# The first four weight units of a two-block transformer kernel: 512 columns over four feature tiles instead of 256 over eight, with x loaded in eight pieces

**Trace summary.** One profiled execution on the slowest core, in us unless ns is written; L12 is line 12 of the kernel. 1 busy time (PEld: TensorE's weight loads), 2 busy tenths in 40 slices (PEclk: granted clock), 3 DMA queues, 4 the chain that ended last, 5 costly groups with the idle time before them and its releaser, 6 DMA issues.

```text
span 1088.9 us, 15698 instructions
## 1 busy us (share of the span) xinstructions
PE 1063.8 (98%) x6390; PEld 936.3 (86%) x6390; DVE 758.1 (70%) x893; ACT 634.1 (58%) x849; POOL 117.6 (11%) x115
## 2 busy tenths in 40 slices
PE   9999999999999999999998999999999999999997
PEld 8988888887999888888887888888899978888886
DVE  6878777667777788766768856565775658665654
ACT  6756666556566676665566535354577876443432
POOL 0000431220000004652100000000000000000000
PEclk9999999999999999999999999999999999999999
DMA  9835785563444446575542574655173334746451
GB/s 338 328 122 182 253 300 178 179 219 123 171 152 179 155 154 222 205 246 198 188 160 78 197 275 166 210 177 201 71 254 133 117 116 155 251 161 225 160 189 39
DMA packets 31142, 202.21 MB, mean 186 GB/s; under 512 B 3640, under 2 KB 3808, under 8 KB 8544
## 3 DMA queue, kind: packets, MB, share of 16 engines
q1 hardware_dynamic: 28032, 189.16, 49.7%
q0 software_dynamic: 3040, 12.07, 3.4%
HBM read 200.15 MB, written 2.63 MB: 186 GB/s over the span
## 4 chain that ended last, share of the span: by engine, by line
PE 79%; DVE 13%; ACT 3%; issue 3%; POOL 1%; DMA 1%; SPq 0%; DVEq 0%; ACTq 0%; POOLq 0%
PE wk L640 19%; PE wk L670 12%; PE acc L616 8%; PE acc L617 8%; PE acc L618 8%; PE wk L616 4%; PE wk L618 4%; PE wk L617 4%; DVE w_lo L308 4%; PE wk L661 2%; DVE region L1815 1%; PE acc L661 1%; DVE x L1611 1%; DVE region L1627 1%; DVE w_lo L319 1%
## 5 line engine op out<-in xcount | busy, mean ns | idle before, releaser
L308 DVE TENSOR_TENSOR w_lo<-raw,w_hi 128x2048 fp32r<-128x2048 f32 x164 | 375.1, 2291 | 55.3 <-ACT w_hi L297 48.3
L297 ACT ACTIVATE w_hi<-raw 128x2048 fp32r<-128x2048 f32 x173 | 329.5, 1908 | 9.9 <-DMA raw<-ws 7.3
L640 PE MATMUL wk<-a_hl,w_hi 128*128 128x512 f32 x1024 | 243.6, 390 | 0.6 <-DVE region L1805 0.5
L640 PEld LDWEIGHTS wk<-a_hl,w_hi 128*128 128x128 f32 x1024 | 190.5, 188 | 40.0 <-DVE region L1805 1.4
L616 PE MATMUL acc<-w_hi,b_hl 128*128 128x512 f32 x432 | 169.1, 391 | 1.5 <-DVE w_lo L308 1.5
L617 PE MATMUL acc<-w_lo,b_hl 128*128 128x512 f32 x432 | 168.6, 390 | 0.0
L618 PE MATMUL acc<-w_hi,b_hl 128*128 128x512 f32 x432 | 168.1, 389 | 0.0
L670 PEld LDWEIGHTS wk<-a_hl,w_lo 128*128 128x128 f32 x1216 | 155.2, 191 | 5.1
L670 PE MATMUL wk<-a_hl,w_lo 128*128 128x256 f32 x1216 | 158.0, 283 | 0.0
L1496 ACT ACTIVATE region<-wk 128x512 f32<-128x512 f32 x30 | 17.9, 597 | 161.2 <-PE wk L670 161.2
L616 PEld LDWEIGHTS acc<-w_hi,b_hl 128*128 128x128 f32 x432 | 81.3, 188 | 18.0 <-issue 2.3
(11 more groups left out here) (256 smaller groups left out, 1570.0 us busy)
## 6 DMA issues: line engine op xcount, KB each, us to landing
raw<-ws SPq DMA_DIRECT2D x173, 1024.0 KB, 5.0
gain<-gains POOLq DMA_DIRECT2D x13, 512.0 KB, 5.4
raw<-ws SPq DMA_DIRECT2D x8, 256.0 KB, 6.4
region<-rows SPq DMA_DIRECT2D x1, 1664.0 KB, 9.7
lines_dram<-line_dram POOLq DMA_DIRECT2D x1, 1536.0 KB, 8.1
bias<-gains POOLq DMA_DIRECT2D x3, 512.0 KB, 5.1
region<-xT SPq DMA_DIRECT2D x4, 256.0 KB, 5.0
x<-x_rows SPq DMA_DIRECT2D x1, 1024.0 KB, 6.9
```

Source lines behind the costliest of these rows:

```text
L297: act.activation(w_hi[:, u % HIGH, :], raw[:, u % RAW, :], ACT.Copy).then_inc(hi_ready, 1)
L308: dve.tensor_tensor(low_of(u), raw[:, u % RAW, :], w_hi[:, u % HIGH, :].bitcast(F32), ALU.subtract).then_inc(lo_ready, 1)
L640: pe.matmul(banks[:, m, :], wh[:, k, m * P:(m + 1) * P], a_hl[:, k, :, :].rearrange("p e t -> p (e t)"), start=k == 0, stop=False, skip_gr ...
```

**Old kernel.**

| what | value |
|---|---|
| time, median of 3 | 1092.21 us |
| profiled execution: time, span | 1090.83 us, 1088.9 us |
| PE, DVE, ACT busy, share of the span | 98%, 70%, 58% |
| PE busy from 7.12 to 19.92 us (units 0, 1) | 12.18 of 12.80 us |
| PE busy from 21.55 to 33.15 us (units 2, 3) | 11.60 of 11.60 us |
| PE busy from 33.15 to 50.59 us (units 4 to 6) | 17.44 of 17.44 us |
| DVE busy from 33.15 to 50.59 us | 16.61 of 17.44 us |
| step of the chain of a 512-column fp32r matmul (72.26 to 73.19 us) | 0.23 us each |
| DMA, 7.12 to 19.92 us | 382 GB/s |
| gelu of 128x256 on ACT, four in a row at 33.24 us | 1.55 us |

**Reference program.**

```
y = rmsnorm(x, norm_g[0, 0])           # x: 256 x 1024
z = gelu(y @ w_in)                     # w_in: 1024 x 2048
u, v = z[:, :1024], z[:, 1024:]
v = layernorm(v, ln_g, ln_b)           # v is what units 0 to 3 compute
v = per group g: ws[g] @ v + b_s       # mixing along the positions
y = (u * v) @ w_out
```

**Change tried.** Units 0 to 3 are cut another way: each holds four feature tiles and 512 columns, so units 0 and 1 together make one half of the columns, units 2 and 3 the other. x comes in eight pieces, one ahead of each of the eight weight pieces of units 0 and 1. The four squares of ScalarE, which stood between the pieces of unit 1, stand behind all eight pieces. The bias table and the mean move from the boundary of units 1 and 2 to the middle of unit 2. The eight gelus of 256 columns become four of 512, and ScalarE's splits of units 4 and 5 both stand behind the first two.

```diff
@@ sync
             for u in range(PIECED):
                 for c in range(PIECES):
-                    if u == 0:
-                        sp_.dma_start(x_in[:, 2 * c:2 * c + 2, :], xT[:, 2 * c:2 * c + 2, :]).then_inc(x_landed[c], 16)
+                    k = PIECES * u + c
+                    sp_.dma_start(x_in[:, k, :], xT[:, k, :]).then_inc(x_landed[k], 16)
@@ tensor
+            def unit_wide(u, ks):
+                f, half = divmod(u - U_GMLP, 2)
+                if u >= PIECED and ks[0] == 0:
                     pe.wait_ge(lo_ready, u + 1)
+                wh = w_hi[:, u % HIGH, :].rearrange("p (k m) -> p k m", k=PIECES)
+                wl = w_lo[:, u % LOW, :].rearrange("p (k m) -> p k m", k=PIECES)
+                for c in ks:
+                    k = PIECES * half + c
+                    if u < PIECED:
+                        pe.wait_ge(alo_ready, k + 1)
+                        if c < PIECES - 1:
+                            pe.wait_ge(piece_lo, (PIECES - 1) * u + c + 1)
                         else:
                             pe.wait_ge(lo_ready, u + 1)
                     for n in range(2):
+                        t = slice(n * P, (n + 1) * P)
+                        mm = three(acc[:, 2 * f + n, :], a_hi[:, k, t], a_lo[:, k, t], wh[:, c, :], wl[:, c, :],
+                                   k == 0, k == DT - 1)
+                if ks[-1] == PIECES - 1:
+                    mm.then_inc(unit_done, 1)
...
-            for q in range(4):
-                unit_token(U_GMLP + q, q, after=J_START if q == 0 else None, res=acc)
-                if q == 1:
-                    line_by_position()
-                    start_mean()
+            unit_wide(U_GMLP, range(PIECES))
+            unit_wide(U_GMLP + 1, range(PIECES))
+            unit_wide(U_GMLP + 2, range(0, 2))
+            line_by_position()
+            start_mean()
+            unit_wide(U_GMLP + 2, range(2, PIECES))
+            unit_wide(U_GMLP + 3, range(PIECES))
@@ scalar
                 for j in range(DT):
-                    act.wait_ge(x_landed[j // 2], 16)
+                    act.wait_ge(x_landed[j], 16)
                     hi_of(a_hi[:, j, :], x_in[:, j, :], ahi_ready, scale=prm[:, g + j:g + j + 1])
-                    if j % 2:
-                        piece_hi_of(act, 0, j // 2)
-                for c in range(PIECES):
-                    piece_hi_of(act, 1, c)
+                    piece_hi_of(act, j // PIECES, j % PIECES)
+                for c in range(NB):
                     act.activation(sq[:, c, :], x_b[:, c, :], ACT.Square).then_inc(x_squared, 1)
...
-            for q in range(4):
-                if 1 <= q < 3:
-                    split_hi(act, U_GMLP + q + CUT)
-                token_copy(U_GMLP + q, q, q, gv, ACT.Gelu_apprx_tanh, v_gelu, src=acc, scaled=True)
+            for f in range(2):
+                act.wait_ge(unit_done, U_GMLP + 2 * f + 2)
+                for n in range(2):
+                    act.activation(gv[:, n, feats(f)], acc[:, 2 * f + n, :], ACT.Gelu_apprx_tanh, scale=rs2[:, T + n:T + n + 1])\
+                       .then_inc(v_gelu, 1)
+                if f == 0:
+                    split_hi(act, U_GMLP + 1 + CUT)
+                    split_hi(act, U_GMLP + 2 + CUT)
             split_hi(act, U_GMLP + 3 + CUT)
@@ vector
                 for j in range(DT):
                     ...
-                    if j % 2:
-                        piece_lo_of(dve, 0, j // 2)
-                for c in range(PIECES):
-                    piece_lo_of(dve, 1, c)
+                    piece_lo_of(dve, j // PIECES, j % PIECES)
...
-                dve.wait_ge(v_gelu, 4 * half + 4)
+                dve.wait_ge(v_gelu, 2 * half + 2)
@@ host
+def wide_units(w):
+    t = w.reshape(2, DT // 2, P, 2, D // 2)
+    return np.ascontiguousarray(t.transpose(3, 0, 2, 1, 4)).reshape(-1, P, UNIT)
...
-    parts += [up_units(w[:, D:], straight(D)), up_units(w[:, :D], straight(D)), down_units(a["a_w_out"][0])]
+    parts += [wide_units(w[:, D:]), up_units(w[:, :D], straight(D)), down_units(a["a_w_out"][0])]
```

More of the change, by code:

```diff
@@ L223, in build @@
         hi_ready, lo_ready, unit_done = sem("hi_ready"), sem("lo_ready"), sem("unit_done")
-        x_landed = [sem(f"x_landed{b}") for b in range(NB)]
+        x_landed = [sem(f"x_landed{k}") for k in range(DT)]
         prm_landed, rest_landed = sem("prm_landed"), sem("rest_landed")
@@ L368, in by_threes @@
             return n != J_POOL
-        def a_ready(n, k):
-            return k + 1 if n == J_START else DT + 4 * n + 3 + k // 4
         def turn(n, h, f):
@@ L735, in token_part @@
                     mm.then_inc(unit_done, 1)
-            def unit_token(u, bank, after=None, hi=a_hi, lo=a_lo, res=wk):
-                if u >= PIECED:
+            def unit_wide(u, ks):
+                f, half = divmod(u - U_GMLP, 2)
+                if u >= PIECED and ks[0] == 0:
                     pe.wait_ge(lo_ready, u + 1)
[L741 to L746, removed]
+                wh = w_hi[:, u % HIGH, :].rearrange("p (k m) -> p k m", k=PIECES)
[6 more added lines that the diff above has]
+                            pe.wait_ge(piece_lo, (PIECES - 1) * u + c + 1)
                         else:
                             pe.wait_ge(lo_ready, u + 1)
-                    if after is not None:
-                        pe.wait_ge(alo_ready, a_ready(after, k))
                     for n in range(2):
[L752 to L755, removed]
+                        t = slice(n * P, (n + 1) * P)
[3 more added lines that the diff above has]
+                    mm.then_inc(unit_done, 1)
             def down_half(u, h, kk, f, k_hi, k_lo, res, first, last):
@@ L1316, in low_copy, with token_copy @@
                 act.activation(dst, banks[:, :, T:2 * T], ACT.Copy).then_inc(done, 1)
-            def token_copy(u, q, bank, dst, func, done, src=wk, scaled=False):
+            def token_copy(u, q, bank, dst, func, done, src=wk):
                 act.wait_ge(unit_done, u + 1)
                 for n in range(2):
-                    scale = rs2[:, T + n:T + n + 1] if scaled else 1.0
-                    act.activation(dst[:, n, q * T:(q + 1) * T], src[:, bank, n * T:(n + 1) * T], func, scale=scale)\
-                       .then_inc(done, 1)
+                    act.activation(dst[:, n, q * T:(q + 1) * T], src[:, bank, n * T:(n + 1) * T], func).then_inc(done, 1)
             act.wait_ge(eps_set, 1)
@@ L1566, in start @@
                 for j in range(DT):
-                    dve.wait_ge(x_landed[j // 2], 16)
+                    dve.wait_ge(x_landed[j], 16)
                     dve.wait_ge(ahi_ready, j + 1)
```

**After the run.** The edit hardly moved the run time (+0.3%).

The kernel takes 1094.92 us after the change, the median of 20 runs (1093.18 to 1097.35); the kernel before took 1091.74 us in 20 runs beside them (1090.31 to 1092.94). The ratio is 1.003, 95% interval 1.0024 to 1.0037: about 3.2 us slower. The profiled execution took 1095.52 us with a span of 1093.7 us.

What follows compares the result with a forecast made beforehand. TensorE is busy almost throughout, so unit 4's start sets the end: a later chain puts it at 35.0 us instead of 33.15, 1.8 us later, giving 1094.0 us, range 1092.4 to 1095.7.

Steps and rivals of the forecast that it cites:

- the start of unit 4: Moment on TensorE taken to move the kernel's end; 33.15 us before, forecast 35.0 us after the change.
- a wait of about 3 us at unit 2: TensorE before unit 2: idle some 3 us, from units 0 and 1 done near 18.2 to low part at about 21.3.
- a later chain: Table at 25 us; copy, unit 3's low part and reciprocal to 29.6; gelus 1.2, unit 4's parts 1.9 and 2.3: 35.0.
- The 1.8 us: Unit 4 starts 1.8 us later, and the kernel stays about that much longer.
- The front gain: Start of kernel: less must land before the first product; units 0 and 1 done near 18.2 us instead of 19.83.
- Unit 2's low part: Operand unit 2 needs: squares end near 16.5 us instead of 15.85, delaying it from 20.64 to about 21.3.
- the first half of unit 2: TensorE work ahead of the moved table and mean, forecast at 2.8 us.
- That the delay stays to the end: Behind unit 4: the kernel stays about 1.8 us longer, since the DVE-bound gate behind it hangs on unit 7.
- The other side: Smaller pieces land early, unit 2 is split by 18.5 us, TensorE runs through, about 1090.0 us; faster 0.12.

**Why the prediction was right, and which term it missed.**

**The main cause.** The change moved 1.7 us of small TensorE work (a bias table and the mean of the squares) from the boundary of units 1 and 2 into the middle of unit 2. At the boundary that work had covered the time in which VectorE still made unit 2's low part, without which TensorE can't start unit 2. And VectorE copies the bias table before it goes on: the copy now came at 27.08 us instead of 20.76, and behind it unit 3's low part at 27.56 instead of 22.94, the reciprocal, the gelus and both parts of unit 4. With the table and the mean put back, and the rest of the change kept, the kernel took 1091.59 us against 1091.46 before (ratio 1.0002, 0.9993 to 1.0011); with them moved, 1094.92 us against 1091.74.

How the delay of unit 4's start adds up, from one profiled execution of each kernel:

| kernel | start of unit 4, us | what is added |
|---|---|---|
| before | 33.15 | |
| before, with the table and the mean moved | 34.15 | the move: 1.0 |
| changed, with the squares of x moved forward | 34.47 | units, pieces and gelus as changed: 0.3 |
| changed, with the wait filled so that the clock holds | 35.59 | the late squares: 1.1 |
| changed | 36.99 | the fallen clock: 1.4 |

The late squares cost this only together with the move: with the table and the mean put back and the squares still late, unit 4 started at 32.71 us.

**Direction and mechanism: right.** The forecast was 1094.0 us (1092.4 to 1095.7), with the start of unit 4 as the moment that decides. It named a wait of about 3 us at unit 2 (3.04 measured) and a later chain of table, copy, unit 3's low part, reciprocal, gelus and the two parts of unit 4. From the start of the copy (27.08 us) to the end of unit 4's low part (36.93) that chain took 9.9 us; the forecast had 10.0 (25 to 35.0).

**The number: nearer than its terms.** The forecast was 1.8 us more than before, and 3.2 were measured. The 1.8 us were added to 1092.21 us, the median of three runs; 20 runs of the same kernel had 1091.74. That 0.5 us brought the forecast nearer to the measured time by luck.

**The front gain: nearly right, and worth nothing.** Units 0 and 1 were to end near 18.2 us instead of 19.83, 1.6 us earlier; the last matmul's record ended 1.3 us earlier (18.71 against 19.99). An earlier end of units 0 and 1 is only a longer wait if the next unit's operands come no sooner. Even with the table and the mean back in place, unit 4 started only 0.44 us sooner (32.71 against 33.15 us), and no gain in time could be measured.

**Unit 2's low part: mis-sized by 0.4 us.** It was to end at 21.3 us and ended at 21.7, because the squares on ScalarE ended at 16.9 instead of 16.5. Up to the fourth piece ScalarE waited 1.09, 0.65 and 0.98 us for transfers of weights; after that it had no gap up to 18.8 us, and the squares stood at the end of that queue. With the squares moved forward again unit 2 started at 20.77 us, and the kernel took 1093.78 us: the late squares are a part of the loss, but TensorE still waited 2.34 us. The forecast had the late squares delay unit 2's low part by 0.7 us (21.3 against 20.64); they delayed unit 2 by 1.0 (21.75 against 20.77).

**The missing term: the clock.** The forecast gave the first half of unit 2 2.8 us, at the pace of other 512-column matmuls. It took 4.44. The granted clock by short stretches in the changed kernel (same columns as any table by stretches: start and end, length, busy time of PE, PEld, DVE, ACT and POOL, then the clock, 1.00 being 2.4 GHz, the DMA share and GB/s):

```profile
20.30:21.30 1.00, 0.00 (x0) 0.00 (x0) 1.00 (x1) 0.99 (x1) 0.00 (x0) 1.00 1.05 439
21.30:22.40 1.10, 0.65 (x3) 0.57 (x4) 0.39 (x1) 1.08 (x2) 0.00 (x0) 1.00 1.06 443
23.00:23.50 0.50, 0.50 (x3) 0.33 (x2) 0.00 (x0) 0.50 (x1) 0.00 (x0) 0.50 1.00 426
24.50:25.50 1.00, 1.00 (x4) 0.81 (x3) 0.00 (x0) 0.00 (x0) 0.00 (x0) 0.50 0.91 379
27.00:28.00 1.00, 1.00 (x8) 0.95 (x8) 0.92 (x2) 0.00 (x0) 0.00 (x0) 1.00 1.02 426
```

Behind the 3.0 us without a matmul the clock fell to 0.50, 1.2 GHz, and it was back at 1.00 in the stretch from 27.0 us. Slow matmuls started 0.42 to 0.43 us apart, fast ones 0.23. The Trainium skill says the same of the slow level in "TensorE: Matmul & The Clock Gate", section "Wait — 56ns, not 53.3ns?": 426.7 ns from start to start for 512 columns; the trace agrees. For the fast level it gives 215.7 ns; here it was about 0.23 us, so the measured number is the one to plan with.

That the loss of clock costs time, and doesn't only stretch work that nobody waits for, was shown by filling the wait with 24 matmuls of zeros: unit 2 started no earlier (21.89 us), its first half took 2.95 us, unit 4 started at 35.59 instead of 36.99 us, and the kernel took 1093.97 us.

**The sum, redone.** 35.0 us forecast for unit 4, plus 0.4 for the low part, plus 1.6 for the first half of unit 2 (1.5 of it the clock) make 37.0; it was 36.99. Of the loss in time, the chain at full clock makes some 2.5 us: with the wait filled the kernel took 1093.97 against 1091.46, and of the runs with a mean clock of 0.999 the five after took 1093.50 and the 17 before 1091.05. The clock adds the rest in most runs: 10 of 20 runs had a mean clock of 0.997 and a median of 1094.92 us, 1.4 us above the five at 0.999, and 5 of 20 had less and took longer still. Where the clock fell is shown for the profiled run alone.

**That the delay stays to the end: right.** The work of VectorE behind unit 7 started at 63.90 us instead of 59.95, 3.95 us later, much as unit 4, and the first matmul behind the 2.1 us wait near 600 us at 603.38 instead of 599.34, 4.04 later. So no slack up to there gave the time back. The whole span was 4.8 us longer than that of the profiled execution before (1093.7 against 1088.9): the other 0.8 us came behind that late wait, where the clock fell a second time, and the same fall shows in kernels without the loss, such as the one with the table and the mean put back.

**The other side.** The forecast gave 0.12 to a faster kernel, if unit 2 were split by 18.5 us. Its low part came at 21.7: its transfer wasn't the limit any more (ScalarE started on unit 2 at 16.91 us, right behind the squares and without a wait), but the squares and sums ahead of it were.

**What to carry to other kernels.**

Small work on the bottleneck engine that sits at a boundary may be covering a wait: before moving it, look up when the operands of the next big step are ready, and whether other engines' queues stand behind the small work's result. Making the steps ahead of such a boundary faster only lengthens the wait, as long as the chain that feeds the next step isn't shortened too. And price an exposed TensorE wait like those of this case (2.1 us near 600 us, 3.0 at unit 2) higher than its length, since the matmuls behind it can run at half the clock: that cost 0.7 to 1.5 us here.

**What the runs showed that I had not expected.**

- The clock fell after the wait was over. TensorE started again at 21.75 us at full pace, with a clock of 1.00 up to 22.40 us, and came to 0.50 from 23.0 us on; so the low clock showed in the useful work behind the wait, and not in the wait.
- The same wait can cost or not. Near 600 us all six kernels have a wait of 2.09 to 2.10 us, far from the change and with the same matmuls behind it. In the kernel before the clock held behind it, in the changed kernel it fell (a row of TensorE's timeline and one of the stretches, first of the kernel before, then of the changed one):

```profile
599.34 1.32 PE L806 MATMUL acc<-ident,region 128*128 128x128 f32 x8 [2.10 <-DVE region L1627]
600.00:602.00 2.00, 2.00 (x17) 2.00 (x18) 2.00 (x1) 1.91 (x3) 0.00 (x0) 1.00 0.00 0
...
603.38 1.97 PE L804 MATMUL acc<-ident,region 128*128 128x128 f32 x8 [2.10 <-DVE region L1624]
604.00:606.00 2.00, 2.00 (x11) 2.00 (x10) 2.00 (x1) 1.21 (x3) 0.00 (x0) 0.50 0.04 8
```

It held in two of the six profiled executions (before; squares moved forward), with 489.6 us from the first matmul behind the wait to the end, and fell in the other four, with 490.3 to 490.6 us. What decides it isn't shown.
- It differs from run to run of the same kernel too. With a wait of 3.04 us at unit 2 in the profiled execution, 15 of 20 runs had a mean clock of 0.997 or less; with 2.34 us, 7 of 12; with the wait filled, none of 11; but of the kernel before, without that wait, 5 of 35. The times of the changed kernel spread over 4.2 us (1093.18 to 1097.35), those of the kernel with the wait filled over 2.0. The Trainium skill states in "TensorE: Matmul & The Clock Gate", section "What's actually happening", that the count of slow matmuls at the start of one kernel varies from run to run. The runs here show such a difference in the mean clock, not in a count of matmuls at the start.
